# Where H, the normed input, begins in a partition: 32 bytes of padding in front of it and 32 behind

## The diff under test

A tile of 32 bytes in each partition is allocated in front of H, and one behind it. Nothing reads or writes them. H then begins at a multiple of 64 bytes, where it began 32 bytes past one; all that is allocated behind H lies 64 bytes further on, at the same place as before relative to a multiple of 64. That order has par, nst and tst at 32 past a multiple of 64, and diag, spare, scr, and in the stages y0, fh, gh and ydh at a multiple of 64; y1, y2, cqn and ckn at 32 past one.

```diff
     wlo = ring(top, "wlo", NLO, [P, UNIT], F32R)
     X = sb(top, "X", [P, 2, D])
     c1 = sb(top, "c1", [P, sum(w for _, w in at1.values())])
+    sb(top, "before_H", [P, 8])
     H2 = sb(top, "H", [P, 8, 2, T], F32R)
+    sb(top, "behind_H", [P, 8])
     Hh, Hl = H2[:, :, 0, :], H2[:, :, 1, :]
```

## What the kernel has to compute

```python
def first_block(x, ...):
    for l in range(DEPTH):
        h = rmsnorm(x, norm1_g[l])
        x = x + gated_parallel_mixer(h, w_in[l], ...)   # z = h @ w_in, three attentions, gates, w_out
        h = rmsnorm(x, norm2_g[l])
        x = x + conv_ffn(h, w_up[l], ...)               # u = h @ w_up, conv, gelu(g) * a, @ w_down
    return rmsnorm(x, final_g)

def second_block(x, ...):
    for layer in range(DEPTH):
        # layer 0: RWKV-7 and block attention; layer 1: dilated attention
        x = _layer_norm(DEEPNORM_ALPHA * x + mixer(x), ln1_g[layer], ln1_b[layer])
        x = _layer_norm(DEEPNORM_ALPHA * x + _sq_relu_mlp(x, mlp_w1[layer], mlp_w2[layer]), ln2_g[layer], ln2_b[layer])
    return x
```

## The kernel as it stood

| what | before |
|---|---|
| median of 3 runs | 1623.95 us (1622.27 to 1624.22) |
| the profiled execution | 1621.97 us, span 1620.2 us |
| TensorE matmul busy | 1573.1 us, 97% |
| TensorE weight load busy | 1424.4 us, 88% |
| VectorE busy | 1107.6 us, 68% |
| ScalarE busy | 929.7 us, 57% |
| GpSimd busy | 299.1 us, 18% |
| granted TensorE clock, share of full | 0.997 |

### Its profile

One profiled execution on the slowest core, in us unless ns is written; L12 is line 12 of the kernel. 1 busy time (PEld: TensorE's weight loads), 2 busy tenths in 40 slices (PEclk: granted clock), 3 DMA queues, 4 the chain that ended last, 5 costly groups with the idle time before them and its releaser, 6 DMA issues. The chain is left out here.

```text
span 1620.2 us, 28649 instructions
## 1 busy us (share of the span) xinstructions
PE 1573.1 (97%) x11824; PEld 1424.4 (88%) x11824; DVE 1107.6 (68%) x1759; ACT 929.7 (57%) x1502; POOL 299.1 (18%) x214
## 2 busy tenths in 40 slices
PE   7999999999999999999999998889999999999998
PEld 6999998999889999989988986768888899978886
DVE  5675656887467665668765587579944777789744
ACT  5687755765457876566654654336543566646531
POOL 0000210433000002104420352015500021108300
PEclk9999999999999999999999999999999999999999
DMA  9434454575543534636554632125565544345651
GB/s 292 144 139 144 141 198 167 190 246 179 193 182 108 168 119 154 220 135 209 185 192 169 236 118 100 35 78 185 205 234 186 205 156 154 108 182 182 234 191 69
DMA packets 45394, 272.78 MB, mean 168 GB/s; under 512 B 4816, under 2 KB 9040, under 8 KB 16464
## 3 DMA queue, kind: packets, MB, share of 16 engines
q1 hardware_dynamic: 44544, 266.23, 47.8%
q10 hardware_dynamic: 720, 4.72, 0.8%
HBM read 269.88 MB, written 1.05 MB: 167 GB/s over the span
## 5 line engine op out<-in xcount | busy, mean ns | idle before, releaser
L317 DVE TENSOR_TENSOR b_wlo<-b_wraw,b_whi 128x2048 fp32r<-128x2048 f32 (+2 forms) x263 | 569.6, 2169 | 189.0 <-PE b_ps L458 131.8
L309 ACT ACTIVATE b_whi<-b_wraw 128x2048 fp32r<-128x2048 f32 (+2 forms) x263 | 467.7, 1779 | 196.8 <-PE b_ps L458 148.3
L377 PE MATMUL b_ps<-b_H,b_whi 128*128 128x256 f32 x1704 | 482.5, 283 | 0.2
L380 PE MATMUL b_ps<-b_H,b_wlo 128*128 128x256 f32 x1704 | 475.7, 279 | 0.0
L379 PE MATMUL b_ps<-b_H,b_whi 128*128 128x256 f32 x1704 | 475.7, 279 | 0.0
L377 PEld LDWEIGHTS b_ps<-b_H,b_whi 128*128 128x128 f32 x1704 | 320.3, 188 | 8.3 <-issue 6.8
L379 PEld LDWEIGHTS b_ps<-b_H,b_whi 128*128 128x128 f32 x1704 | 320.4, 188 | 0.6
L380 PEld LDWEIGHTS b_ps<-b_H,b_wlo 128*128 128x128 f32 x1704 | 320.2, 188 | 0.0
L423 PE MATMUL b_ps<-b_H,b_whi 128*128 128x512 f32 x448 | 155.7, 391 | 0.0
L1517 POOL TENSOR_TENSOR b_fl<-b_ab,b_fh 128x256 fp32r<-128x256 f32 x44 | 93.7, 2130 | 213.7 <-ACT b_fh L1490 213.7
L424 PE MATMUL b_ps<-b_H,b_wlo 128*128 128x256 f32 x448 | 126.3, 282 | 0.0
(11 more groups left out here) (359 smaller groups left out, 2725.2 us busy)
## 6 DMA issues: line engine op xcount, KB each, us to landing
b_wraw<-in_w SPq DMA_DIRECT2D x221, 1024.0 KB, 4.9
b_wraw<-in_w SPq DMA_DIRECT2D x35, 512.0 KB, 3.5
b_wraw<-in_w SPq DMA_DIRECT2D x6, 768.0 KB, 4.5
b_bias<-in_rpb SPq DMA_DIRECT2D x8, 512.0 KB, 10.7
b_gains<-in_gains ACTq DMA_DIRECT2D x4, 1024.0 KB, 5.2
b_X<-in_x SPq DMA_DIRECT2D x2, 512.0 KB, 5.4
b_cA<-in_cA SPq DMA_DIRECT2D x2, 512.0 KB, 9.1
out<-b_X SPq DMA_DIRECT2D x4, 256.0 KB, 2.1
```

Source lines behind the costliest of these rows:

```text
L309: e.activation(whi[u % NHI][:, 0:n], raw[u % NRAW][:, 0:n], ACT.Copy).then_inc(up("w_hi", "whi", u))
L317: e.tensor_tensor(wlo[u % NLO][:, 0:n], raw[u % NRAW][:, 0:n], hi.bitcast(F32), ALU.subtract).then_inc(up("w_lo", "wlo", u))
L377: e.matmul(out, wh, x.hi[:, kk, :], start=k == 0, stop=False)
L380: ins = e.matmul(out, wl, x.hi[:, kk, :], start=False, stop=last)
```

## Expected

TensorE, busy 97% of the span, was taken to bound the kernel. The only term counted was H as stationary operand: 1623.95 - 2.5 = 1621.4 us, range 1613 to 1627 us.

## Timing with the edit

Change in run time: +0.75%.

| | before | after |
|---|---|---|
| median | 1623.11 us (1622.16 to 1624.22, 4 runs) | 1635.4 us (1632.91 to 1637.33, 4 runs) |
| ratio | | 1.0075, 95% interval 1.006 to 1.009 |
| span of the profiled execution | 1620.2 us | 1631.1 us |
| TensorE matmul busy | 1573.1 us | 1584.9 us |
| VectorE busy | 1107.6 us | 1108.0 us |

The kernel became slower by 0.75%, 12.3 us between the medians. The range that was forecast ended at 1627.

What follows compares the result with a forecast made beforehand.

Steps and rivals of the forecast that it cites:

- a tile's place relative to a multiple of 64: Premise for all tiles: of the large ones only H changes this place, so any gain comes from reading or writing H.
- The matmuls on all other tiles: TensorE matmuls that don't use H: no gain or loss counted, as only H was held to change its place.
- H as stationary operand: First stages, 512-column matmuls: 396 ns against 389 with aligned gl; 480 x 7 ns = 3.4 us, counted as about 2.5 us gain.
- H as moving operand: Matmuls moving H, 256 and 512 columns: aligned y0 and weights aren't faster in the trace, so nothing expected.
- its count of 174 in 20 us: First feed-forward stage: 174 matmuls of 256 columns moving H start in 20 us, 115 ns each.
- The strongest way to a slower kernel: 256-column matmuls: aligned H runs like y0, 119.6 not 116.7 ns; 15 us, up to 1639 us; slower by over 0.2%: 0.13.

## Afterwards

### Why the prediction was wrong

**The main cause.** The kernel lost 12.3 us, and most of it comes from tiles that the change wasn't about. The padding pushed everything behind H by 64 bytes. The activations of the feed-forward and MLP stages, fh, fl, gh and gl, had stood at a multiple of 256 bytes from the weight buffers and no longer do. Each of the 1296 matmuls of 512 columns that has one of them as its stationary operand then starts about 233 ns after the last instead of 227 ns, 8.4 us when added up over the whole trace, of the 10.9 us by which the profiled execution grew. With only what lies behind H moved, by the same 64 bytes, the kernel took 1631.12 us (+8.3 us). With H alone moved it took 1628.06 us (+5.2 us), and those matmuls lasted 389 ns as before, against 395 or 396 in the changed kernel.

**The step that failed.** The prediction took a tile's place relative to a multiple of 64 as the only thing that counts, and so held that of the large tiles only H changes. The matmuls on all other tiles were a term of its sum put at nothing, and those on fh, fl, gh and gl cost 8.4 us. A tile 64 bytes further on was taken to be a tile that hadn't moved. With everything moved by 64 bytes, the weight buffers too, the time stayed (ratio 1.0002), and with what is behind H moved by 256 bytes it stayed as well (1.0001), while moves of 64 and 128 bytes cost these 1296 matmuls 8.4 and 7.1 us. What gh, gl, fh and fl have to keep, modulo 256 bytes, is their distance to tiles that lie before H, and not their own alignment to 64. That those tiles are the weight buffers, which the same matmuls read, is the likely reading; no run moved the weight buffers alone.

**The gain from H as stationary operand didn't come.** The prediction read 396 ns with H and 389 ns with gl as unaligned against aligned and counted 2.5 us of gain. Nothing of it came: H stayed at 395 or 396 ns at every place that was tried, 32, 64 and 128 bytes past a multiple of 256 in its distance to the weights. The difference was real, and it fits what gh and fh did: gl stood at a multiple of 256 from the weights, and H at none of these places did. No run put H at such a multiple, so that it would then last 389 ns is argued and not shown. The same rows fit both readings; what would have told them apart was to ask what else differs between the two tiles.

**H as moving operand.** The prediction put this term at nothing too. In the changed kernel the 448 matmuls of 512 columns that move H went from 391 to 396 ns, 2.2 us, and the narrow ones of 256 columns took 2.9 us more over the whole trace. This is the smaller part of the loss. It isn't a matter of H's place alone: with H moved alone the narrow ones lost 4.4 us, and with only the tiles behind H moved, H and the weights standing still, they lost 1.9 us. The prediction's 115 ns from one narrow start to the next was a little short, as its count of 174 in 20 us includes matmuls that had started before the window; its own other rows have 116.7. Nothing in its sum hangs on it.

**The warning was in the rows and was written down too small.** The strongest way to a slower kernel was put as: H, once aligned, runs like y0, at 119.6 ns instead of 116.7, up to 1639 us. Its direction was right, and its sentence named the relation between two operands. But that it came near the measured 1635.4 us is luck: it charged the whole 15 us to the narrow matmuls on H, which lost 2.9 us, and left out the tiles behind H, where most of the loss was. And y0 was taken for a model of the new H, and it isn't one: y0 stood at a multiple of 256 from the weights, and H never came there. In the changed kernel y0 left that multiple, and its 24 matmuls in the first mixer became faster:

```profile
122.05 0.28 PE L379 MATMUL b_ps<-b_y,b_whi 128*128 128x256 f32 x1
...
124.88 0.28 PE L379 MATMUL b_ps<-b_H,b_whi 128*128 128x256 f32 x1
```

24 starts take 2.83 us, 117.9 ns each, where they took 119.6. So the distance that was best for gh and fh as stationary operands beside 512 moving columns was not the best one for this tile as moving operand.

**What stays open.** Why a distance in memory costs time is not shown. Where gh is stationary the weights move, and both are read by TensorE, but ScalarE and VectorE work on other weight buffers at the same time. Against two operands of TensorE as the whole story stands this: with H at the same distance from the weights, the wide matmuls on H took 396 ns when the tiles behind had moved by 0 or 64 bytes, and 394 ns when they had moved by 128; and the narrow ones lost 1.9 us when only the tiles behind H moved. The Trainium skill, in "SBUF — State Buffer", section "SBUF: two separate sides", gives TensorE a second, independent read port for its weight loads and says that TensorE never waits on another engine there. From that one would expect that the distance between tiles can't matter; the 227 and 233 ns measured here decide against it, whatever the mechanism is.

### What to carry to other kernels

A pad is not local: it moves every tile allocated behind it, so compare the distances between tiles before and after, modulo 256 bytes and not only 64 in a kernel like this one. If one tile is to move, take its bytes back right behind it, so that the rest keeps its distance; that alone saved more than half of the loss here (5.2 us instead of 12.3). A kernel whose TensorE is busy 97% of its span pays for a few ns per matmul in full. When two tiles differ in speed, a difference in alignment is one explanation among several, and the rows of a third tile at a third distance test it.

### What the runs showed of the hardware that was not expected

- The distance between the starts of 512-column fp32r matmuls, weights moving and activations stationary, is 226.7 ns when the two tiles stand a multiple of 256 bytes apart, and 233.3 ns when they stand 64 bytes off it. At 128 bytes off, the duration is 395 ns against 389, and the 1296 matmuls together take 7.1 us more against 8.4 at 64.
- Moving all tiles together by 64 bytes changes nothing: 1623.55 against 1622.78 us.
- Moving only the tiles behind H by 64 bytes makes the narrow matmuls on H slower by 1.9 us in all, though neither H nor the weights that they read have moved.
- The place of H alone, 32 bytes further on, is worth 0.38% of the time (interval 0.25 to 0.5%), without any change in an instruction count, in the duration of a weight load (188 ns) or in the clock (0.996).
